# A transformer layer: x is normalised in halves and transposed before its modulation; four projection groups are summed side by side

### What does this kernel compute?

```python
def layer_norm(x, g=None, b=None):
    xf = x.astype(jnp.float32)
    mu = jnp.mean(xf, -1, keepdims=True)
    var = jnp.mean(jnp.square(xf - mu), -1, keepdims=True)
    y = (xf - mu) * lax.rsqrt(var + LN_EPS)
...
def adaln(c, w, b):
    mod = jax.nn.silu(c) @ w + b
    shift, scale, gate = jnp.split(mod, 3, axis=-1)
    return shift[:, None], scale[:, None], gate[:, None]
...
def mixer(h, w_in, ...):
    proj = h @ w_in                       # (1024 x 1024) @ (1024 x 4352)
    qa, ka, va, qb, kb, vb, gl = jnp.split(proj, SPLIT_POINTS, axis=-1)
...
def reference(x, c, ada_w, ada_b, w_in, ...):
        shift, scale, gate = adaln(c, ada_w[l, 0], ada_b[l, 0])
        h = layer_norm(x) * (1.0 + scale) + shift
        y = mixer(h, w_in[l], ...)
        x = layer_norm(ALPHA * x + gate * y, ln_g[l, 0], ln_b[l, 0])
        ...                               # second adaLN, then the mixture of experts
```

### Which lines change?

The statistics, square root, reciprocal and application run for tiles 0 to 3 and then for tiles 4 to 7. Each half is transposed as 8 groups of 4 blocks, over six PSUM banks, ahead of the adaLN matmuls in TensorE's queue; ScalarE and VectorE copy the groups in turn, unmodulated, into a new buffer xTr, which lies where hTl is written later. The modulation then reads xTr instead of PSUM. The first weight chunk is loaded, rounded and subtracted in two halves of 4 slices. Its four groups are summed side by side, with the slice k in the outer loop. The bias table's tiles have another place.

```diff
+        xTr = at("xTr", 40, [P, NK, S])
...
+            if ci == 0:
+                return [(v[:, 4 * f:4 * f + 4, :], w_rows[:, 4 * f:4 * f + 4, c0:c0 + 256]) for f in (1,)]
...
+        def raw_bank(q):
+            return bank(1 + q % 6)
+
+        def raw_dst(q):
+            return xTr[:, q % NK, (q // NK) * 512:(q // NK) * 512 + 512]
...
                 sp.wait_ge(ada_mm, ci + 1)
+                if ci == 0:
+                    sp.dma_start(WR[0][:, 0:1024].rearrange("p (k n) -> p k n", k=4),
+                                 w_rows[:, 0:4, COL_K:COL_K + 256]).then_inc(w0_in, 16)
                 load_chunk(ci)
...
-            act.wait_ge(ln0, 25)
-            nc.scalar.activation(rstd[:, :], rstd[:, :], ACT.Sqrt).then_inc(ln0_sq, 1)
+            for hf in range(2):
+                act.wait_ge(ln0, 18 * hf + 13)
+                nc.scalar.activation(rstd[:, 4 * hf:4 * hf + 4], rstd[:, 4 * hf:4 * hf + 4], ACT.Sqrt).then_inc(ln0_sq, 1)
+                for q in range(8 * hf, 8 * hf + 8, 2):
+                    act.wait_ge(xt_mm, q + 1)
+                    nc.scalar.copy(raw_dst(q), raw_bank(q)).then_inc(xt_raw["a"], 1)
...
+            high_first(0, w0_hi)
+            act.wait_ge(xt_raw["v"], 8)
             act.wait_ge(ss_one, 2)
             for k in range(NK):
-                act.wait_ge(xt_mm, k + 1)
                 if k >= 2:
                     act.wait_ge(h_split, split_by(k - 2))
-                nc.scalar.activation(hraw[:, k % 2, :], ps[:, (1 + 2 * (k % 3)) * BANK:(3 + 2 * (k % 3)) * BANK],
-                                     ACT.Identity, bias=sscol[:, k:k + 1], scale=sscol[:, 8 + k:9 + k]).then_inc(xt_a, 1)
+                nc.scalar.activation(hraw[:, k % 2, :], xTr[:, k, :], ACT.Identity, bias=sscol[:, k:k + 1], scale=sscol[:, 8 + k:9 + k]).then_inc(xt_a, 1)
...
+            def raw_take(hf):
+                for q in range(8 * hf + 1, 8 * hf + 8, 2):
+                    dve.wait_ge(xt_mm, q + 1)
+                    v.tensor_copy(raw_dst(q), raw_bank(q)).then_inc(xt_raw["v"], 1)
+
+            for t in range(4):
+                ln_stats(t)
+            ln_eps(0)
             dve.wait_ge(silu_e, 1)
...
+            ln_apply(0)
...
+            raw_take(0)
+            for t in range(4, NT):
+                ln_stats(t)
+            ln_eps(1)
+            ln_apply(1)
+            raw_take(1)
...
+            low_first(0, w0_hi, w0_lo)
             for k in range(NK):
...
-                if k == 5:
-                    low(0)
+                if k == 1:
+                    low_first(1, w_hi, w_lo)
...
+            pe.wait_ge(btab_ev, 3)
+            for q in range(16):
+                k, hf = q % NK, q // NK
+                if k == 0:
+                    pe.wait_ge(ln0, 18 * (hf + 1))
+                if q >= 6:
+                    eng_, n = raw_taken(q - 6)
+                    pe.wait_ge(xt_raw[eng_], n)
+                for t in range(4):
+                    last = nc.tensor.transpose(raw_bank(q)[:, t * P:(t + 1) * P], xs[:, 4 * hf + t, k * P:(k + 1) * P], ident[:, :])
+                last.then_inc(xt_mm, 1)
+
             pe.wait_ge(silu_v, 3)
             for ch in range(4):
                 ada(ch, 0)
...
-            for k in range(NK):
-                if k >= 3:
-                    pe.wait_ge(xt_a, k - 2)
-                b0 = 1 + 2 * (k % 3)
-                for t in range(NT):
-                    last = nc.tensor.transpose(ps[:, b0 * BANK + t * P:b0 * BANK + (t + 1) * P], xs[:, t, k * P:(k + 1) * P], ident[:, :])
-                last.then_inc(xt_mm, 1)
...
+            pe.wait_ge(w0_lo, 1)
+            for k in range(NK):
+                pe.wait_ge(h_split, split_by(k))
+                if k == 4:
+                    pe.wait_ge(w_lo, 1)
+                for g in range(4):
+                    c0, half = (g // 2) * P, slice((g % 2) * 512, (g % 2) * 512 + 512)
+                    last = split_product(bank(g), wh[:, k, c0:c0 + P], wl[:, k, c0:c0 + P], hTh[:, k, half], hTl[:, k, half],
+                                         k == 0, k == NK - 1)
+                    if k == NK - 1:
+                        last.then_inc(proj_mm, 1)
```

More of the change, by code:

```diff
@@ L109, in mixer_moe_kernel @@
         xs = at("xs", 72, [P, NT, D])
-        onehot = at("onehot", 40, [NBUCKET, TAB])
-        relb = at("relb", 45, [NBUCKET, 12])
-        btab = at("btab", 46, [12, TAB])
+        onehot = at("onehot", 144, [NBUCKET, TAB])
+        relb = at("relb", 149, [NBUCKET, 12])
+        btab = at("btab", 150, [12, TAB])
+        xTr = at("xTr", 40, [P, NK, S])
         flip = at("flip", 200, [P, P])
@@ L262, in mixer_moe_kernel @@
         xt_mm, xt_a = sem("xt_mm"), sem("xt_a")
+        xt_raw = {"a": sem("xt_raw_a"), "v": sem("xt_raw_v")}
+        w0_in, w0_hi, w0_lo = sem("w0_in"), sem("w0_hi"), sem("w0_lo")
         o_hi = sem("o_hi")
@@ L370, in chunk_src, with raw_taken @@
                         for t in range(2) for j in range(2)]
+            if ci == 0:
+                return [(v[:, 4 * f:4 * f + 4, :], w_rows[:, 4 * f:4 * f + 4, c0:c0 + 256]) for f in (1,)]
             return [(v[:, :, :], w_rows[:, :, c0 + i * 256:c0 + (i + 1) * 256])]
+        def raw_bank(q):
+            return bank(1 + q % 6)
+        def raw_dst(q):
+            return xTr[:, q % NK, (q // NK) * 512:(q // NK) * 512 + 512]
+        def raw_taken(q):
+            return ("v" if q % 2 else "a"), q // 2 + 1
         def chunk_in(eng, ci):
@@ L713, in high, with high_first @@
                 nc.scalar.copy(WH[ci % 2][:, :], WR[ci % 2][:, :]).then_inc(w_hi, 1)
+            def high_first(f, signal):
+                act.wait_ge(*((slot_in["R0"], 16) if f else (w0_in, 16)))
+                nc.scalar.copy(WH[0][:, f * 1024:(f + 1) * 1024], WR[0][:, f * 1024:(f + 1) * 1024]).then_inc(signal, 1)
+            high_first(0, w0_hi)
+            act.wait_ge(xt_raw["v"], 8)
             act.wait_ge(ss_one, 2)
             for k in range(NK):
-                act.wait_ge(xt_mm, k + 1)
                 if k >= 2:
                     act.wait_ge(h_split, split_by(k - 2))
-                nc.scalar.activation(hraw[:, k % 2, :], ps[:, (1 + 2 * (k % 3)) * BANK:(3 + 2 * (k % 3)) * BANK],
-                                     ACT.Identity, bias=sscol[:, k:k + 1], scale=sscol[:, 8 + k:9 + k]).then_inc(xt_a, 1)
+                nc.scalar.activation(hraw[:, k % 2, :], xTr[:, k, :], ACT.Identity, bias=sscol[:, k:k + 1], scale=sscol[:, 8 + k:9 + k]).then_inc(xt_a, 1)
                 if k % 2:
@@ L725, in _ @@
                     nc.scalar.copy(hTh[:, k, :], hraw[:, k % 2, :]).then_inc(h_cast, 1)
-                if k == 4:
-                    high(0)
+                if k == 1:
+                    high_first(1, w_hi)
             high(1)
@@ L900, in _, with ln_stats, ln_at, ln_eps @@
             v = nc.vector
+            def ln_stats(t):
+                dve.wait_ge(x_in[t // 2], 16)
+                if t >= 2:
+                    dve.wait_ge(ln0, ln_at(t - 2))
+                for hf in range(2):
+                    v.bn_stats(stat[:, t % 2, 6 * hf:6 * hf + 6], xs[:, t, hf * 512:(hf + 1) * 512]).then_inc(ln0, 1)
+                dve.wait_ge(ln0, ln_at(t) - 1)
+                v.bn_aggr(mv[:, t, :], stat[:, t % 2, :]).then_inc(ln0, 1)
+            def ln_at(t):
+                return 18 * (t // 4) + 3 * (t % 4 + 1)
+            def ln_eps(hf):
+                dve.wait_ge(ln0, 18 * hf + 12)
+                v.tensor_scalar(rstd[:, 4 * hf:4 * hf + 4], mv[:, 4 * hf:4 * hf + 4, 1], EPS, None, ALU.add).then_inc(ln0, 1)
+            def ln_apply(hf):
+                dve.wait_ge(ln0_sq, hf + 1)
+                v.reciprocal(rstd[:, 4 * hf:4 * hf + 4], rstd[:, 4 * hf:4 * hf + 4]).then_inc(ln0, 1)
+                dve.wait_ge(ln0, 18 * hf + 14)
+                for t in range(4 * hf, 4 * hf + 4):
+                    v.tensor_scalar(xs[:, t, :], xs[:, t, :], mv[:, t, 0:1], rstd[:, t:t + 1], ALU.subtract, ALU.mult).then_inc(ln0, 1)
+            def raw_take(hf):
[5 more added lines that the diff above has]
+            ln_eps(0)
             dve.wait_ge(silu_e, 1)
@@ L949, in low, with low_first @@
                 v.tensor_tensor(WL[ci % 2][:, :], WR[ci % 2][:, :], WH[ci % 2][:, :].bitcast(F32), ALU.subtract).then_inc(w_lo, 1)
+            def low_first(f, taken_, signal):
+                dve.wait_ge(taken_, 1)
+                part = slice(f * 1024, (f + 1) * 1024)
+                v.tensor_tensor(WL[0][:, part], WR[0][:, part], WH[0][:, part].bitcast(F32), ALU.subtract).then_inc(signal, 1)
+            low_first(0, w0_hi, w0_lo)
             for k in range(NK):
@@ L1365, in _ @@
             last.then_inc(ss_mm, 1)
-            pe.wait_ge(ln0, 26 + NT)
-            pe.wait_ge(btab_ev, 3)
             pe.wait_ge(ss_one, 2)
-            for k in range(NK):
-                if k >= 3:
-                    pe.wait_ge(xt_a, k - 2)
-                b0 = 1 + 2 * (k % 3)
-                for t in range(NT):
```

(15 more changed lines are left out.)

### Where does the old version spend its time?

One profiled execution on the slowest core, in us unless ns is written; L12 is line 12 of the kernel. 1 busy time (PEld: TensorE's weight loads), 2 busy tenths in 40 slices (PEclk: granted clock), 3 DMA queues, 4 the chain that ended last, 5 costly groups with the idle time before them and its releaser, 6 DMA issues.

```text
span 1480.8 us, 19644 instructions
## 1 busy us (share of the span) xinstructions
PE 1328.3 (90%) x6536; PEld 1062.2 (72%) x6536; DVE 920.4 (62%) x1396; ACT 681.1 (46%) x1070; POOL 146.6 (10%) x215
## 2 busy tenths in 40 slices
PE   3699999999998999999989971999999999999962
PEld 0579888888885666888878861777777777777730
DVE  5411111111016776656668867899999999999948
ACT  0411111121126666861020111788888888888822
POOL 0000000000001111210000000111111111111055
PEclk9899999999999999999999985999999999999987
DMA  9401022133229541002453365969961656196163
GB/s 343 167 29 58 29 58 57 52 105 107 92 93 339 208 178 58 2 30 87 127 194 110 118 253 213 357 219 395 398 249 56 226 196 257 57 366 232 68 217 138
DMA packets 115057, 241.99 MB, mean 163 GB/s; under 512 B 15877, under 2 KB 45317, under 8 KB 112953
## 3 DMA queue, kind: packets, MB, share of 16 engines
q1 hardware_dynamic: 98408, 195.99, 37.3%
q0 software_dynamic: 6192, 22.55, 4.5%
q10 hardware_dynamic: 10400, 22.71, 4.0%
HBM read 198.16 MB, written 43.06 MB: 163 GB/s over the span
## 4 chain that ended last, share of the span: by engine, by line
PE 82%; DVE 10%; DMA 4%; ACT 2%; issue 2%; ACTq 0%; DVEq 0%; POOLq 0%; SPq 0%; POOL 0%
PE ps L1381 18%; PE ps L1383 18%; PE ps L1382 18%; PE ps L1449 4%; PE ps L1633 4%; PE ps L1637 3%; PE ps L1634 3%; PE ps L1512 2%; PE ps L1472 2%; PE ps L1434 2%; DMA A<-in_ada_w_dram 1%; DVE hh L1297 1%; PE ps L1623 1%; PE ps L1354 1%; PE ps L1558 1%
## 5 line engine op out<-in xcount | busy, mean ns | idle before, releaser
L1278 DVE TENSOR_TENSOR RL<-EXP,RH 128x1024 fp32r<-128x1024 f32 x312 | 367.5, 1218 | 9.3 <-ACT RH L839 7.1
L839 ACT CAST RH<-EXP 128x1024 fp32r x312 | 325.3, 1051 | 76.7 <-PE ps L1637 38.3
L949 DVE TENSOR_TENSOR WL<-WR,WH 128x2048 fp32r<-128x2048 f32 x21 | 48.1, 2290 | 241.0 <-ACT WH L713 241.0
L1381 PE MATMUL ps<-hTh,WH 128*128 128x512 f32 x480 | 187.9, 392 | 6.5 <-ACT hraw L721 6.5
L1382 PE MATMUL ps<-hTh,WL 128*128 128x512 f32 x480 | 187.6, 391 | 0.0
L1383 PE MATMUL ps<-hTl,WH 128*128 128x512 f32 x480 | 187.5, 391 | 0.0
L1381 PE MATMUL ps<-RH,xTh 128*128 128x512 f32 x416 | 162.7, 391 | 3.9 <-DVE RL L1278 3.9
L1383 PE MATMUL ps<-RL,xTh 128*128 128x512 f32 x416 | 162.5, 391 | 0.0
L1382 PE MATMUL ps<-RH,xTl 128*128 128x512 f32 x416 | 162.4, 390 | 0.0
L1381 PEld LDWEIGHTS ps<-hTh,WH 128*128 128x128 f32 x480 | 90.7, 189 | 25.6 <-ACT hraw L721 6.7
L1382 PEld LDWEIGHTS ps<-hTh,WL 128*128 128x128 f32 x480 | 90.7, 189 | 18.8
(11 more groups left out here) (296 smaller groups left out, 2266.3 us busy)
## 6 DMA issues: line engine op xcount, KB each, us to landing
EXP<-in_exp_w_dram SPq DMA_DIRECT2D x45, 2048.0 KB, 11.5
A<-in_ada_w_dram SPq DMA_DIRECT2D x8, 2048.0 KB, 10.0
WR<-in_w_in_dram SPq DMA_DIRECT2D x15, 1024.0 KB, 5.6
expert_rows<-ysb ACTq DMA_DIRECT2D x26, 512.0 KB, 4.6
gates<-gst ACTq DMA_DIRECT2D x32, 256.0 KB, 2.0
A<-in_ada_w_dram SPq DMA_DIRECT2D x8, 1024.0 KB, 10.6
expert_rows<-zero1k SPq DMA_DIRECT2D x4, 2048.0 KB, 18.0
gin<-gates SPq DMA_DIRECT2D x32, 256.0 KB, 2.9
```

The lines of the kernel that those rows point to most:

```text
L839: nc.scalar.copy(RH[ch % 4][:, :], EXP[:, bass.ds(off + ch * 1024, 1024)]).then_inc(chunk_hi, 1)
L949: v.tensor_tensor(WL[ci % 2][:, :], WR[ci % 2][:, :], WH[ci % 2][:, :].bitcast(F32), ALU.subtract).then_inc(w_lo, 1)
L1278: v.tensor_tensor(RL[ch % 4][:, :], EXP[:, bass.ds(off + ch * 1024, 1024)], RH[ch % 4][:, :].bitcast(F32), ALU.subtract).then_inc(chunk_lo, 1)
L1381: mm(out_, lh, rh, start=first, stop=False)
```

### What were the times without the change?

| quantity | value |
|---|---|
| median of 3 runs | 1485.4 us (1483.41 to 1487.79) |
| span of the profiled execution | 1480.8 us |
| TensorE matmul busy | 1328.3 us (90%) |
| VectorE busy | 920.4 us (62%) |
| ScalarE busy | 681.1 us (46%) |
| chain that ended last | PE 82%, DVE 10%, DMA 4%, ACT 2%, issue 2% |
| DMA share of the time from 20 to 40 us | 1.02 and 1.01 of each 10 us stretch's 1.0 |
| granted TensorE clock, 50 to 60 us, 60 to 70 us, 70 to 80 us | 0.74, 0.75, 1.00 |
| one projection matmul in the chain, first and later | 0.43 us, 0.23 us |
| second eviction by VectorE of the first chunk's groups starts | 79.15 us |

### Faster or slower?

New time over old: 0.9958, so close to no change.

The changed kernel takes 1479.85 us (median of 16 runs, 1476.33 to 1483.1), the one before 1485.22 us (median of 16). The ratio is 0.9958, with a 95% interval of 0.9947 to 0.9969: 5.4 us less by the two medians, 6.2 by the ratio, 4.6 to 7.9 by its interval. 8.5 us were forecast; 1479.85 lies inside the range of 1472 to 1482.

What follows compares the result with a forecast made beforehand. A chain, not TensorE, was taken to bound the kernel where the change acts: TensorE starts 8 to 10 us earlier, the first chunk's use ends near 75.5 instead of 84.4, gain 8.5 us, so 1477 us, range 1472 to 1482.

Steps and rivals of the forecast that it cites:

- What bounds the stretch: From the last adaLN round to the projections: a chain bounds, not TensorE; an earlier end of four groups carries to the end.
- The main cause: Ahead of the first projection matmul (60.33 us): transposes, eight modulations and splits in turn; taking transposes off starts TensorE 8 to 10 us earlier.
- That the side-by-side sums don't starve: First chunk's projections: ready k slices come about every 1.8 us, twelve matmuls take 2.7, so TensorE doesn't starve.
- The delay of the modulation columns: Behind both halves' transposes and four adaLN rounds: columns there at 47 to 49 us, 4 to 6 us later than before.
- The way to the other side: Transposes wait longer for VectorE, adaLN rounds at low clock, weight loads delayed: adds about 10 us, ends at 1487; slower 0.03.

### Why was the prediction right, and where its sizes were off?

In this section a round is the 16 matmuls of TensorE that read one of the four adaLN weight loads; the modulation columns (scale and shift) need all four. A slice is 128 channels of x for all tokens; it is modulated and split before the projections read it. The third weight chunk's first matmul serves as a mark of how early or late TensorE runs.

**What bounds the stretch.** The forecast said that a chain of dependent steps, not TensorE, sets when the projections start, and that an earlier start carries to the end. Both hold. The first projection matmul moved from 60.33 to 54.05 us; the third weight chunk starts 6.85 us earlier and the last stage, at some 1430 us, 6.95 us earlier. The time fell from 1485.22 to 1479.85 us: 5.4 us by the medians, 6.2 (4.6 to 7.9) by the ratio of the runs. In the one profiled execution of each kernel 3.7 us of the lead are lost again among the last tiles, where the change edits nothing, so the timed runs are the measure.

**The main cause.** The transposes are done early and the modulation no longer reads PSUM, and the weights of the first chunk are prepared first, so TensorE needs only the first ready slice instead of all eight modulations (the last ended at 59.33 us) and the weights' remainder (written at 60.22): 3.37 us pass from the first modulation to the first projection matmul, where 15.81 passed. This saves 12.44 us. Against it, the modulation starts 6.16 us later (50.68 against 44.52), because the transposes of the second half and all four adaLN rounds now run one after another in TensorE's queue. The difference is the 6.28 us by which the projections start earlier. The forecast named the transposes and modulations as what held the start; that the weights' remainder held it as well, and ended 0.9 us later, it did not name. The saving rests on three parts together: early transposes, weights prepared first, and four groups summed side by side. The next table takes parts back or moves them (starts and time in us):

| kernel | first modulation | first projection matmul | third chunk | time |
|---|---|---|---|---|
| before | 44.52 | 60.33 | 116.05 | 1485.2 |
| changed | 50.68 | 54.05 | 109.20 | 1479.85 |
| changed, groups in turn again | 50.44 | 53.81 | 117.76 | 1485.69 |
| changed, weights of the first chunk prepared late | 50.36 | 66.43 | 122.14 | 1489.11 |
| before, weights of the first chunk prepared first | 46.15 | 59.63 | 114.98 | 1482.81 |
| changed, second half's transposes behind three adaLN rounds | 44.97 | 48.34 | 104.70 | 1473.84 |

With the four groups summed in turn again, the start stays early, but one group has three matmuls a slice and is done with most slices before the next comes, at a granted clock of 0.51 from 54 to 66 us; the gain is gone whole. With the weights prepared late, TensorE waits 16.45 us for their remainder. With the weights prepared first in the kernel before, the way from the modulation to the projections is 2.3 us shorter, and TensorE then waits for the eighth modulation. No run takes back the early transposes alone: in that last one the groups are summed in turn as well, so what the transposes are worth by themselves is argued from its waits, not measured.

**That the side-by-side sums don't starve.** The forecast set 2.7 us of matmuls against a slice every 1.8 us, for the first chunk's four groups summed slice by slice. It holds: between 54 and 78 us TensorE is busy for 23.95 of 24 us.

**The delay of the modulation columns: the step that was mis-sized.** The forecast had them at 47 to 49 us, 4 to 6 us later than before; they were written at 50.5, 7.3 later. The rounds were nearly right (7.07 us against 7.7 for four). The transposes were not. Those of the second half were put down as starting at 33.8 us and taking 3.7 to 5.5; they started at 35.43 and took 6.33. Both errors have one root: TensorE had been idle ahead of each half's transposes, 4.12 us and 10.09 us, and most of them ran at its low level, 1.2 GHz. The granted clock is 0.50 from 32 to 40 us and 0.58 in the stretch from 35 to 42:

```profile
35.00:42.00 7.00, 6.57 (x36) 6.25 (x40) 2.65 (x5) 2.34 (x4) 0.00 (x0) 0.58 0.46 193
42.00:49.00 7.00, 6.76 (x64) 1.82 (x56) 0.59 (x2) 1.04 (x1) 0.00 (x0) 1.00 0.59 182
...
54.00:78.00 24.00, 23.95 (x99) 19.64 (x100) 15.29 (x14) 14.06 (x14) 0.00 (x0) 0.93 0.29 98
```

(busy time by stretch of the changed kernel: TensorE's matmuls, its weight loads, VectorE, ScalarE, GpSimd, then the granted clock, the DMA share and GB/s). The Trainium skill, "TensorE: Matmul & The Clock Gate", section "Part 1: The HAM clock gate (the "warmup" mystery)", says that the clock is halved when the engine was idle and restored after sustained work; by that rule the trace agrees, with 0.58 here and 1.00 in the next stretch. With the same transposes put right behind an adaLN round they took 3.71 us. The first half's took 5.69 and held VectorE's four copies back, so its statistics of the second half began at 25.98 us in place of the assumed 24.5. (That these ran at the low level is read from their durations; the last section has them.) So the projections started at 54.05 instead of 50.5 to 52.5, and the gain was 6.9 us in the trace instead of 8.5. The forecast had the first chunk's last matmuls end at 84.4 us in the kernel before and at 75.5 in the changed one, which makes 8.9 and not 8.5; the evictions behind them start at 84.59 and 77.74, so the miss is all on the changed kernel's side.

**What the delay is worth.** With these 32 transposes moved behind the third adaLN round, nothing else changed, the projections start at 48.34 us, the third chunk 4.5 us earlier than in the changed kernel, and the time is 1473.84 us against 1479.85. The order of TensorE's queue, work with late data ahead of work with early data, is thus where the change gave back part of its gain. In the reordered kernel three rounds no longer wait (5.1 us), the transposes run at the high clock (2.6), and they start later (2.0 the other way).

**The way to the other side** was that all four rounds run at the low clock, 3.50 us each, and that delayed weight loads join that. The rounds took 7.07 us together: the transposes had kept TensorE busy just ahead of them, and the granted clock rose from 0.50 to 1.00 at about 40.9 us, still among the transposes. The first chunk's load was indeed delayed, issued at 43.67 us against 27.87, since it waits for the first round; its first half had landed by 47.83, ahead of the modulation columns, and held nothing up.

### What carries over to other kernels?

Ahead of a matmul phase list every gate of its first matmul and when each one opens. Here these were the modulations, whose PSUM banks the transposes shared, and the weights' remainder. Preparing the weights first and nothing else gained 1.1 us in the trace and 2.3 in the medians, not clear of noise; early transposes and side-by-side sums with late weights lost 4.0. Opening both gates gained 6.9 us in the trace, and only because four sums side by side gave TensorE enough work for each arriving slice.

In a queue that runs in order, put work whose data comes late behind work whose data is there: 32 transposes waited for VectorE until 35.43 us and held back four adaLN rounds, the first of which started at 25.18 us once only the first half's transposes stood ahead of it; with the 32 placed behind the third round the kernel was 4.5 us ahead in the trace and 6.0 in the medians. Work moved into an idle stretch of TensorE is to be costed at the low clock.

### What did the runs show of the hardware that was not expected?

**Two engines, 0.01 us apart.** In the last stage VectorE combines a tile from two SBUF operands while GpSimd adds on the tile before, also from SBUF. In the profiled execution of the kernel before VectorE takes 1.22 us and GpSimd 3.43 when both start at 1464.57. In the changed kernel GpSimd starts at 1465.31 and VectorE at 1465.32, and the roles are swapped: GpSimd takes 2.34 us, VectorE 3.41. One of them runs at its own length (1.22 us for VectorE, 2.34 for GpSimd) and the other ends only after it: in the kernel before, GpSimd's addition ends 2.21 us behind VectorE's step, whether it starts with it (3.43 us long), 0.25 us later (3.19) or 0.76 later (2.68). Since VectorE is the one on the chain, a lost tie costs about 1.8 us: the two tiles stand 7.69 us apart in place of 5.85. The Trainium skill, "SBUF — State Buffer", section "SBUF: two separate sides", describes an exclusive lock on a shared port, taken for a whole instruction by whichever starts first; by that rule the trace agrees where the starts are well apart: with VectorE 0.76 us ahead GpSimd is the lengthened one, and with GpSimd 0.39 us ahead (1457.62 against 1458.01) VectorE is, at 3.03 us. At 0.01 us the recorded starts do not tell who wins: in the kernel before GpSimd is recorded at 1470.41 and VectorE at 1470.42, the same order as in the changed kernel, and there VectorE keeps its 1.23 us. The six profiled executions had two such tiles (the changed kernel), one (groups in turn, second half behind three rounds, weights first) and none (before, weights late). It was not tested whether the change has a part in it; it was found in kernels with and without the change, and each such tile shifts a single span by almost 2 us. That the weights-late kernel stands 6.1 us behind in its trace and only 4.0 in the medians would fit ties that the kernel before loses in its other runs, but this is argued, not shown.

**A clock of 1.00 that the durations deny.** The first half's transposes of the changed kernel start at 19.65 us; the first 14 take 3.0 us (0.21 each), the 18 behind them 2.67 us (0.15 each, on the mean). The copies, one behind each group of four transposes, start 0.85 us apart at first (20.78, 21.63, 22.48) and 0.43 or 0.44 at last (24.07, 24.50, 24.94, 25.38), so the speed doubled on the way, as between the two levels seen later (32 in 6.33 us, mostly at 0.50, and 32 in 3.71 at 1.00). Yet the granted clock of the whole stretch is given as 1.00. In the kernel before the first adaLN round took 3.40 us and the second 1.92 under a given clock of 1.00, where the third took 3.50 under 0.57. Before the profile has shown its first change of the clock, durations tell the level better than this column.
